# Moving the head gate of a hybrid decoder trunk from VectorE to ScalarE and GpSimd

**Trace summary.** The page is one execution under the profiler, slowest core; times in us unless marked ns, Lnnn a source line. Parts: engine busy times, 40 slices in busy tenths (PEclk is TensorE's granted clock), DMA queues, the critical chain, the costliest instruction groups (busy, mean ns, idle before and its releaser), DMA issues.

```text
span 1437.0 us, 26719 instructions; the slowest of 8 cores (1406.7 to 1437.0 us)
## 1 busy us (share of the span) xinstructions
PE 1226.7 (85%) x8920; PEld 655.5 (46%) x8920; DVE 697.8 (49%) x1487; ACT 578.4 (40%) x926; POOL 223.9 (16%) x184
## 2 busy tenths in 40 slices
PE   1468788788788789999998886999999999899993
PEld 0235455555455434444453434454444444444453
DVE  0357887888788677112222666532221221134455
ACT  4434554454454343223234654533232223523333
POOL 0243323323333200311221121200000000000000
PEclk9989999999999778888999998999999999999995
DMA  9963354254243397311226333342212114613212
GB/s 273 322 207 87 95 177 120 81 158 147 66 147 113 112 26 34 95 52 52 81 89 218 134 131 120 117 146 77 86 60 88 41 42 134 225 60 118 74 60 74
DMA packets 80228, 163.07 MB, mean 113 GB/s; under 512 B 19808, under 2 KB 42464, under 8 KB 70368
## 3 DMA queue, kind: packets, MB, share of 16 engines
q1 hardware_dynamic: 80096, 161.36, 38.3%
HBM read 134.09 MB, written 27.26 MB: 112 GB/s over the span
## 4 chain that ended last, share of the span: by engine, by line
PE 69%; DVE 11%; issue 9%; DMA 5%; ACT 4%; DVEq 1%; POOL 1%; SPq 0%; ACTq 0%; POOLq 0%
PE PS L388 51%; PE PS L654 10%; DVE arena L887 4%; DVE arena L886 4%; DMA arena<-xT 2%; PE PS L561 2%; DVE arena L943 2%; DMA arena<-wada 2%; DMA arena<-wd 1%; PE PS L608 1%; ACT arena L676 1%; PE PS L482 1%; PE PS L599 1%; PE PS L431 0%; ACT arena L839 0%
## 5 line engine op out<-in xcount | busy, mean ns | idle before, releaser
L388 PE MATMUL PS<-arena 128*128 128x512 bf16 (+1 forms) x4320 | 881.9, 364 | 60.1 <-DVE arena L886 19.6
L388 PEld LDWEIGHTS PS<-arena 128*128 128x128 bf16 x4320 | 394.7, 102 | 484.6 <-issue 182.1
L886 DVE TENSOR_TENSOR arena<-arena,PS 128x512 bf16<-128x512 f32 (+3 forms) x230 | 174.4, 763 | 245.1 <-PE PS L388 226.0
L887 DVE SCALAR_TENSOR_TENSOR arena<-arena,PS 128x128 f32<-128x128 f32 (+1 forms) x336 | 136.4, 408 | 206.4 <-ACT arena L807 112.8
L887 DVE SCALAR_TENSOR_TENSOR arena<-PS,arena 128x512 f32<-128x512 f32 (+2 forms) x146 | 98.5, 685 | 167.6 <-PE PS L654 108.4
L654 PE MATMUL PS<-arena 128*128 128x512 bf16 (+1 forms) x880 | 175.0, 359 | 1.2 <-DVE arena L886 0.7
L854 ACT ACTIVATE arena<-PS 128x512 f32<-128x512 f32 (+1 forms) x110 | 58.4, 532 | 213.6 <-PE PS L388 213.6
L676 ACT ACTIVATE arena<-arena 128x2048 bf16<-128x2048 f32 (+2 forms) x68 | 117.0, 1727 | 34.8 <-DMA arena<-wd 12.3
L654 PEld LDWEIGHTS PS<-arena 128*128 128x128 bf16 x880 | 80.6, 102 | 80.4 <-issue 5.7
L807 ACT ACTIVATE arena<-PS 128x512 f32<-128x512 f32 (+1 forms) x80 | 42.5, 533 | 158.3 <-PE PS L388 154.5
L839 ACT ACTIVATE arena<-arena 128x512 bf16<-128x512 f32 (+1 forms) x80 | 44.8, 560 | 140.6 <-DVE arena L887 119.2
(11 more groups left out here) (75 smaller groups left out, 823.3 us busy)
## 6 DMA issues: line engine op xcount, KB each, us to landing
arena<-wada SPq DMA_DIRECT2D x24, 1024.0 KB, 8.1
arena<-wgu SPq DMA_DIRECT2D x22, 1024.0 KB, 5.9
arena<-win SPq DMA_DIRECT2D x18, 1024.0 KB, 9.5
arena<-xT SPq DMA_DIRECT2D x8, 2048.0 KB, 21.4
arena<-wd SPq DMA_DIRECT2D x16, 704.0 KB, 4.5
nhs<-arena SPq DMA_DIRECT2D x8, 1024.0 KB, 5.6
arena<-wmb SPq DMA_DIRECT2D x8, 1024.0 KB, 4.9
x1s<-arena SPq DMA_DIRECT2D x4, 2048.0 KB, 8.2
```

The costliest lines, as they stand in the source:

```text
L388: i = e.matmul(out, lhsT=wv[:, k, col:col + 128], rhs=act[:, k, c0:c0 + n], start=k == 0, stop=k == kc - 1)
L886: TT = lambda out, in0, in1, op: e.tensor_tensor(out=out, in0=in0, in1=in1, op=op)
L887: STT = lambda out, in0, sc, in1, op0, op1: e.scalar_tensor_tensor(out=out, in0=in0, scalar=sc, in1=in1, op0=op0, op1=op1)
```

**Old kernel.**

| | before |
|---|---|
| time, median of 3 (lowest, highest) | 1442.21 us (1441.03, 1558.81) |
| profiled execution's own time | 1438.5 us |
| its span, slowest core | 1437.0 us |
| busy over the span: PE, DVE, ACT, POOL | 85%, 49%, 40%, 16% |
| 300 to 450 us (head stage): PE, DVE, ACT, POOL busy | 123.20, 125.88, 72.06, 50.25 us of 150 |
| granted TensorE clock there | 0.94 |

**Reference program.**

```python
o, s_new = chunked_gated_recurrence(q, k, v, logf, s0)   # (B, L, H, V)
o = o * lax.rsqrt(jnp.mean(jnp.square(o), axis=-1, keepdims=True) + RMS_EPS)
o = o.reshape(B, L, D_HGRN) * hgrn_norm_w * jax.nn.silu(z_og)
```

**Modification.** VectorE no longer calls `gated`. ScalarE copies the output bank with the head's norm weight as scale into `T1` (`scaled`, right behind `squares`), and GpSimd multiplies `T1` by the gate in place, at the end of its step, two tiles behind. TensorE's next outputs into `PS[7]` wait for ScalarE's copy (`t0`) in place of VectorE's multiply (`t1`). `normed` still waits for `t1`, which GpSimd now raises.

```diff
 # TensorE, outs(i)
                 if i:
-                    e.wait_ge(s["t1"], i)
+                    e.wait_ge(s["t0"], i)
                     e.wait_ge(s["os"], i)
 # ScalarE
+            def scaled(i):
+                h, t = HJ[i]
+                c0, n = TILES[t]
+                if i == 0:
+                    e.wait_ge(s["ug"], 2)
+                    e.wait_ge(s["ua"], 2)
+                if i >= 10:
+                    e.wait_ge(s["y"], i - 9)
+                e.activation(out=T1[h % 2][:, c0:c0 + n], in_=PS[7][:, :n], func=AF.Copy, scale=NW2[:, h:h + 1]).then_inc(s["t0"], 1)
...
                     squares(it - 2)
+                    scaled(it - 2)
 # VectorE
-            def gated(i):
-                h, t = HJ[i]
-                c0, n = TILES[t]
-                e.wait_ge(s["os"], i + 1)
-                e.wait_ge(s["sg"], i + 1)
...
-                STT(T1[h % 2][:, c0:c0 + n], PS[7][:, :n], NW2[:, h:h + 1], SG[i % 3][:, :n], ALU.mult, ALU.mult).then_inc(s["t1"], 1)
...
                 if 0 <= it - 2 < NJ:
-                    gated(it - 2)
                     row_sums(it - 2)
 # GpSimd
+            def gated(i):
+                h, t = HJ[i]
+                c0, n = TILES[t]
+                e.wait_ge(s["t0"], i + 1)
+                e.wait_ge(s["sg"], i + 1)
+                e.tensor_tensor(out=T1[h % 2][:, c0:c0 + n], in0=T1[h % 2][:, c0:c0 + n], in1=SG[i % 3][:, :n], op=ALU.mult).then_inc(s["t1"], 1)
...
                         e.tensor_copy(out=wslot(w), in_=STG[stg_slot[w]]).then_inc(s["cast"], 1)
+                if i >= 2:
+                    gated(i - 2)
+            gated(NJ - 2)
+            gated(NJ - 1)
```

More of the change, by code:

```diff
@@ L982, in states @@
                         STT(S0[:, g * 4:(g + 1) * 4, :], v3(PS[5 + g % 2][:, :], 4), C1[:, h:h + 1], S0[:, g * 4:(g + 1) * 4, :], ALU.mult, ALU.add).then_inc(s["sa"], 1)
-            def gated(i):
-                h, t = HJ[i]
-                c0, n = TILES[t]
-                e.wait_ge(s["os"], i + 1)
-                e.wait_ge(s["sg"], i + 1)
-                if i == 0:
-                    e.wait_ge(s["ua"], 2)
-                    e.wait_ge(s["ug"], 2)
-                STT(T1[h % 2][:, c0:c0 + n], PS[7][:, :n], NW2[:, h:h + 1], SG[i % 3][:, :n], ALU.mult, ALU.mult).then_inc(s["t1"], 1)
             def row_sums(i):
```

**After the run.** Run time went up by 1.6%.

The changed kernel took 1463.76 us (median; 1462.45 at the lowest) against 1441.62 us for the kernel before in the same session, with one execution more than in the table above: 1.0161 times, 95% interval 1.0129 to 1.0193. Each of the two medians counts one execution in a slower state of the chip (1599.07 and 1558.81 us), and the ratio is that of the means of the others, 1463.32 and 1440.09 us. The profiled execution took 1463.55 us, its span is 1462.0 us.

What follows compares the result with a forecast made beforehand. VectorE was taken as the head stage's tightest engine, TensorE close behind: 45 us saved minus 24 us of contention leaves 21; as TensorE takes over the pace, 12 us was counted, giving 1430 us, range 1407 to 1450.

Steps and rivals of the forecast that it cites:

- The price of contention: Head stage: GpSimd's new multiply stalls VectorE's root operations and scans, 24 us in all.
- stalled 17-wide root operations: Two steps per head: the multiply runs beside VectorE's 17-wide operations, 16 stalls of about 0.9 us, 14 us.
- scans held at the head boundary: Behind the state multiply, the new multiply can hold a scan once per head: 8 of 1.2 us, 10 us.
- the saving: Head stage: VectorE loses its gate multiplies and its waits for ScalarE's squares; 45 us if all on the path.
- gate multiplies: VectorE, head stage: 0.75 us removed on each of 32 full tiles, 24 us, and some 3 us on 8 narrow ones.
- waits for ScalarE's squares: VectorE no longer waits for the squares: 14.8 us in a 280 us stretch, perhaps 20 us in the head stage.
- The strongest way to the other side: Multiply lands on scans in most steps: 50 us stalls against 27 saved, about 1465 us; slower by over 2% got 0.08.

**Why the prediction was wrong.**

The prediction was 1430 us (range 1407 to 1450), 12 us faster; the kernel became 22 us slower, 1463.76 against 1441.62 us. The main cause: GpSimd's multiply costs about 2.0% of the time, 29 us, because it holds VectorE's scans and 17-wide root operations, while relieving VectorE of the gate bought only 0.4%, 6 us. With the multiply left out and the rest of the change kept, the kernel took 0.9960 times the kernel before; with it, 1.0161 times. The two ratios come from two chips; from the first to the last of the 40 steps the profiles show 437.8 us with the multiply, 411.8 us without it and 415.1 us before, which puts its cost at 26 us and the relief at 3 us.

- **The price of contention was nearly right.** The prediction put 24 us on it: 14 us for stalled 17-wide root operations in two steps per head, 10 us for scans held at the head boundary, the step that begins a new head. It was 26 to 29 us. By the starts of the steps 1.5 us per head (12 us in eight) went to the two root steps, where a 17-wide operation took 1.05 us beside the multiply in place of 0.17 us. At the boundary it was 2.2 us per head, 18 us, more than forecast. There the multiply falls right behind the state multiply, GpSimd's 3.64 us product of the sample states, and the new multiply and VectorE's second scan take 2.18 and 2.21 us in place of 1.27 and 1.19 us. With only this multiply moved behind `Q2`, GpSimd's first product, of the next step, the second scan took 1.19 us again and the kernel 1.0063 times the kernel before. The trace shows the holding outright: VectorE's first scan, 1.22 us elsewhere, takes 3.98 us and ends 1.08 us behind the state multiply, while state updates that read PSUM keep their usual 0.35 us beside GpSimd's cast. The Trainium skill, "SBUF — State Buffer", section "Who interferes with whom", says that VectorE and GpSimd share a pair of SBUF ports, which an operation holds to its end while the other blocks, and that a VectorE operation with one SBUF input outside certain fast modes does not contend; the trace agrees, with these 3.98 and 0.35 us.
- **The step that failed is the saving: 45 us taken off VectorE (27 us of gate multiplies and 20 us of waits for ScalarE's squares, which add up to 47), of which, less 24 us of contention, a little over half was counted.** The saving was worth 6 us. Part of it did come back: per head 1.1 us in the steps into tiles 3 and 4 and 0.8 us in the step into tile 0. Three things ate the rest. First, in the step into tile 2 TensorE sets the pace: it takes 8.78 us before and 8.72 us in every variant, with TensorE idle for 0.01 us of it in the mean, although VectorE has 0.75 us less to do. Second, at the boundary the state multiply sets the time: VectorE came 0.9 us earlier to its first scan and waited that much longer, and the second scan began 4.64 us after the state multiply's start in both kernels. VectorE's waits for the squares, which the prediction took as 20 us to be had, lay right behind the boundary, where TensorE's outputs come late; they did not go but turned into waits for TensorE's row sums, 25.6 us between 170 and 450 us (29.3 us with the multiply left out) where the squares had cost 14.8 us and the row sums 2.4 us.
- **Third, a price that the prediction did not have: TensorE's clock.** TensorE reaches the boundary earlier, but the sample states come no sooner, so it stands there 3.4 us (without the multiply) or 4.4 us (with it) in place of 2.5 us. The eight matmuls behind that wait took 3.17 us at a granted clock of 0.59 without the multiply and 3.46 us at 0.54 with it, in place of 1.90 us at 1.00. Without the multiply, unread matmuls put into that wait brought the clock back to 1.00 and the time from 0.9960 to 0.9893 times the kernel before, 9.5 us. So even with the clock kept up VectorE's relief is worth 1.07%, 15 us, a third of the 45 us. In the changed kernel the same unread matmuls brought 1.0161 down to 1.0052, and the 437.8 us of the 40 steps to 425.5 us. The Trainium skill, "TensorE: Matmul & The Clock Gate", section "Why this matters for your kernels", warns of idle gaps between bursts of matmuls that lower the clock; the trace agrees, 0.54 behind a wait of 4.37 us and 1.00 behind one of 2.47 us.
- **The strongest way to the other side** gave 1465 us, close to what came, but by luck: its mechanism was that the multiply lands on the scans in most steps. It does so only once per head; in the ordinary steps both scans kept 1.22 and 1.20 us.

Two things stay open. Leaving out only the two multiplies beside the root operations shortened these steps by 1.4 us per head; the profile shows about half of that at the end of the stage (431.7 against 437.8 us), but the time, 1.0113 times with an interval of 1.0068 to 1.0157, is too uncertain to confirm it. And at 19 of 56 boundaries (seven heads on eight cores) the unread matmuls in the changed kernel did not keep the clock up; what decides there was not found.

**What to carry to other kernels.**

An engine that is busy 84% of a stage may still have its waits set by others: before counting what a lighter engine saves, look step by step at what ends the wait behind it, and whether the time saved only becomes a longer wait there. GpSimd is not free for SBUF work beside VectorE: place such an operation where VectorE reads PSUM, not ahead of scans and small SBUF operations; moving one multiply per head in this way took back about half of the loss. And a wait of TensorE that grows by a microsecond can cost more than that microsecond: here a wait of 3.39 in place of 2.47 us was followed by eight matmuls that took 3.17 in place of 1.90 us.

**What the runs showed of the hardware that was not expected.**

- The clock does not follow from the last wait alone. In the kernel before, waits of 1.1 to 2.6 us at the boundary left the next eight matmuls at 1.9 us in 44 of 56 cases, but four waits of 2.0 to 2.4 us there were followed by eight matmuls of 2.45 to 3.59 us; in the changed kernel with 3.45 us of unread matmuls in the wait, 14 of 56 boundaries had a wait of 1.1 to 1.4 us left and were followed by eight matmuls of 2.98 to 3.52 us.
- Contention costs both sides: the multiply itself grew from 1.27 to 2.18 us where a scan had been waiting behind the state multiply. The scan ended 1.12 us after the multiply's start (344.17 against 343.05 us), which suggests that it ran first.
- ScalarE's copy with a scale per partition took 0.69 us, its square of the same tile 0.59 us; no run here shows a cost of it: with it kept and GpSimd's multiply left out the kernel took 0.9960 times the kernel before.
